# A hybrid recurrent, attention and expert-lookup block on eight cores: one expert per partition and gather, six gathers in flight, a ring of 17 slabs, and padding kept out by seven decay columns per tile

## The diff under test

Second half: a gather now fetches, for each partition (a token and one of two heads), one of that partition's own 16 experts. `expert` and `gate` are 128 x 16 per round and come straight out of `choose`; the spreading, `group`, `rep`, `x_rep`, the two parts of `hn` and `own_row` are gone. The token rows are widened once, by two matmuls, to `x_wide`, 128 x 1024. `w_sel` is the product of `fold` with the activations. The query bias is turned once to columns (`pq_bias`), ahead of the quarters of `o_lru`; ScalarE scales the queries and adds the bias after the turn. All four rounds' queries and scores stand ahead of the first expert output on TensorE; VectorE chooses rounds 0 and 1 ahead of the first dot product, 2 after batch 0 and 3 after batch 2 (`CHOSEN_AFTER`). The gathers have 39 buffers and six semaphores, and each waits for the landing of the one six before it. The ring has 17 places. First half: `ib * real_t` is gone; instead `scan` multiplies seven columns of the decay, the first of each block of 64 tokens after the first, with `carried`, the value of `real_t` at the column before. The file's line numbers move: L468 becomes L457, L1030 becomes L999, L1247 becomes L1216, L1358 becomes L1320.

```diff
+CHOSEN_AFTER = {0: 2, 2: 3}
-RING = 15
+RING = 17
-FRONT_SLOTS, WIDE_SLOTS, RING_SLOTS, ROUT_SLOTS = 10, 2, 3, 2
-ROW_SLOTS = FRONT_SLOTS + WIDE_SLOTS + RING_SLOTS + ROUT_SLOTS
+FRONT_SLOTS, EARLY_SLOTS, WIDE_SLOTS, ROUT_SLOTS, LATE_RING_SLOTS = 10, 8, 2, 2, 12
+FIRST_RING_SLOTS = RING - LATE_RING_SLOTS
+AT_ONCE = FRONT_SLOTS + EARLY_SLOTS + WIDE_SLOTS + FIRST_RING_SLOTS + ROUT_SLOTS
+ROW_SLOTS = AT_ONCE + LATE_RING_SLOTS
+LANES = 6
...
+        def landed(i):
+            return gathered[i % LANES], 16 * (i // LANES + 1)
...
                     sp.wait_ge(lru_done, KB)
-                    sp.dma_start(halves, late_halves).then_inc(halves_loaded, 16)
+                    sp.dma_start(gain_rows, lates.rearrange("(h t) n -> h t n", h=2)[:, 0, :])\
+                        .then_inc(halves_loaded, 16)
                     sp.wait_ge(gated, KB)
+                    sp.dma_start(bias_rows, late_halves).then_inc(halves_loaded, 16)
                     sp.dma_start(keys[:], sub_keys).then_inc(keys_loaded, 16)
-                    sp.dma_start(late[:, 0:N_FIRST], lates).then_inc(late_loaded, 16)
...
                 pool.wait_ge(gate_sig, m + 1)
-                step.chain(pool.tensor_tensor(ib[:, m, :], ib[:, m, :], xc[:, m % PLACES, :], ALU.mult))
-                pool.tensor_tensor(ib[:, m, :], ib[:, m, :], real_t[:], ALU.mult).then_inc(gated, 1)
+                pool.tensor_tensor(ib[:, m, :], ib[:, m, :], xc[:, m % PLACES, :], ALU.mult).then_inc(gated, 1)
...
                         if i >= ROW_SLOTS:
                             pool.wait_ge(*used_by[i - ROW_SLOTS])
+                        elif i >= AT_ONCE:
+                            pool.wait_ge(slab_used, FOLDED_ORDER.index(late_slab(i)) + 1)
+                        if i >= LANES:
+                            pool.wait_ge(*landed(i - LANES))
                         pool.indirect_dma_start(
                             rows_of(i), None, (u_emb, v_emb)[table],
-                            bass.IndirectOffsetOnAxis(expert[:, r, h2, g:g + 1], 0))\
-                            .then_inc(gathered[i % ROW_SLOTS], 16)
+                            bass.IndirectOffsetOnAxis(expert[:, r, GROUPS * h2 + g:GROUPS * h2 + g + 1], 0))\
+                            .then_inc(gathered[i % LANES], 16)
...
             def scan(m):
+                starts = rb[:, m % PLACES, OWN::OWN]
+                dve.wait_ge(square_ready, m + 1)
+                chain(v.tensor_tensor(starts, starts, carried[:], ALU.mult))
...
+            def query_scale(r):
+                for p in range(2):
+                    act.wait_ge(slab_used, DONE[f"pq{r}"] - (p == 0))
+                    a(q_pk[:, p, :], bank[QUERY_BANK[r % 2][p]][:, 0:P], ACT.Copy, scale=rms2[:, 3:4])\
+                        .then_inc(q_ready, 1)
...
+            pe.wait_ge(halves_loaded, 32)
+            pe.wait_ge(gate_sig, KB)
+            for r in range(ROUNDS):
+                for p in range(2):
+                    rows_, at = (gain_rows, LATE["pq"] + P * p) if r == 0 else (bias_rows, QDIM * (r - 1) + P * p)
+                    last = nc.tensor.transpose(bank[BIAS_BANK][:, 4 * r + 2 * p:4 * r + 2 * p + 2],
+                                               rows_[:, at:at + P], ident[0:2, 0:2])
+            last.then_inc(bias_turned, 1)
+            mm(bank[GAIN_BANK][:], bias_rows[:, EYE:EYE + P], gain_rows[:, 0:HALF], start=True, stop=True).then_inc(gain_mm, 1)
             pe.wait_ge(sum_read, READ["g_attn"])
...
+            query_sums(0)
+            query_turns(0)
+            pe.wait_ge(keys_loaded, 16)
+            key_scores(0)
+            pe.wait_ge(hn_ready, 1)
+            for h in range(2):
+                at = slice(OWN * h, OWN * (h + 1))
+                mm(bank[WIDE_BANK[h]][:], fold[at, :], hn[at, :], start=True, stop=True).then_inc(wide_mm, 1)
+            query_sums(1)
+            for r in range(1, ROUNDS):
+                query_turns(r)
+                if r + 1 < ROUNDS:
+                    query_sums(r + 1)
+                key_scores(r)
             for batch in range(2 * ROUNDS):
-                r, h2 = divmod(batch, 2)
-                more = h2 == 0 and r + 1 < ROUNDS
-                if more:
-                    queries(r + 1)
                 expert_outputs(batch)
-                if more:
-                    spread_both(r + 1)
```

More of the change, by code:

```diff
@@ L1024, in expert_dots @@
                     slot = rows_of(i)
[L1025 to L1027 removed]
+                    dve.wait_ge(*landed(i))
+                    if batch == 0 and g == 0:
+                        dve.wait_ge(wide_ready, 2)
                     if g == 0 and batch >= 2:
                         dve.wait_ge(acts_ready, batch - 1)
[L1030 removed]
+                    v.tensor_tensor_reduce(slot, slot, x_wide[:], 1.0, 0.0, ALU.mult, ALU.add,
                                            dots[:, batch % 2, g:g + 1]).then_inc(dot_done, 1)
@@ L1052, in _ @@
+            dve.wait_ge(inv_rms2_ready, 1)
+            v.scalar_tensor_tensor(out=hn[:], in0=h1[:], scalar=rms2[:, 3:4], in1=bank[GAIN_BANK][:],
                                    op0=ALU.mult, op1=ALU.mult).then_inc(hn_ready, 1)
-            query_bias(0, 1)
             dve.wait_ge(mat_loaded, 16)
-            chain(v.tensor_copy(iota_i[:], matof("iota", TOPK)))
+            do(v.tensor_copy(iota_i[:], matof("iota", TOPK)))
+            dve.wait_ge(q_turned, 2)
+            for h in range(2):
+                last = v.tensor_scalar(q_pk_t[:, 1, OWN * h:OWN * (h + 1)], bank[TURN_BANK[1]][:, OWN * h:OWN * (h + 1)],
+                                       pq_bias[:, 2 + h:3 + h], None, ALU.add)
@@ L1056, in _ @@
+            last.then_inc(q_t_other, 1)
             choose(0)
-            experts_out(0)
+            choose(1)
             gates(0)
             for batch in range(2 * ROUNDS):
-                r, h2 = divmod(batch, 2)
-                more = h2 == 0 and r + 1 < ROUNDS
-                if more:
-                    for p in range(2):
-                        query_bias(r + 1, p)
                 expert_dots(batch)
+                if batch == 1:
+                    gates(1)
                 expert_weights(batch)
-                if more:
-                    choose(r + 1)
-                    experts_out(r + 1)
-                    gates(r + 1)
+                if batch in CHOSEN_AFTER:
+                    choose(CHOSEN_AFTER[batch])
+                    gates(CHOSEN_AFTER[batch])
@@ L1284, in _, with query_sums @@
             quarter("out", merged, 1, 1, (1,))
-            def spread_late(i):
-                n = (HALF, QDIM)[i]
-                mm(bank[2 + i][:, 0:n], halves[:, N_ROWS:], halves[:, HALF * i:HALF * i + n], start=True, stop=True)\
-                    .then_inc(late_mm, 1)
-            def queries(r):
-                if r:
-                    pe.wait_ge(q_ready, 2 * r)
-                    pe.wait_ge(rep_ready, 2 * GROUPS)
+            def query_sums(r):
+                if r >= 2:
+                    pe.wait_ge(q_ready, 2 * r - 2)
                 for half_k in range(2):
@@ L1355, in expert_outputs @@
                     i = gather_index(batch, 1, g)
[L1356 removed]
+                    pe.wait_ge(*landed(i))
                     for h in range(2):
```

287 lines of the change are left out of this document (104 added, 183 removed).

## What the kernel has to compute

```python
xn   = rmsnorm(h, g_mix)                      # 512 x 1024
proj = xn @ w_in + b_in                       # lru_x, lru_g, q, k, v, g_lru, g_attn
y_lru  = scan(h_t = a_t*h_{t-1} + mult*(i*xc)) * gelu(lru_g)     # xc: causal conv of lru_x; a, i from block gates
y_attn = sliding-window attention(q, k, v)    # chunks of 64, window 128, sinks
h  = h + (sig(g_lru)*(y_lru @ w_o_lru) + sig(g_attn)*(y_attn @ w_o_attn)) @ w_out
hn = rmsnorm(h, g_ffn)
# peer_ffn, 8 heads:
q = (hn @ w_q + b_q).reshape(T, 8, 2, 128)
s = einsum('thpd,hpkd->thpk', q, sub_keys)    # 2 x 128 scores a head
s_top, i_top = top_k(s, 16)
cand = s_top[:, :, 0, :, None] + s_top[:, :, 1, None, :]
best, pos = top_k(cand, 16);  expert = i_top[0]*128 + i_top[1] at pos;  gates = softmax(best)
act = gelu(einsum('td,thkd->thk', hn, u_emb[expert]))
h  = h + einsum('thk,thkd->td', gates*act, v_emb[expert])
```

## The kernel as it stood

| | |
|---|---|
| median of 3 runs | 416.4 us (415.45 to 416.97) |
| the profiled execution's own time | 413.14 us |
| its span, slowest core (core 0) | 411.3 us; the eight cores 404.1 to 411.3 |
| busy: TensorE, VectorE, ScalarE, GpSimd | 274.6, 255.2, 96.4, 206.2 us |
| moved by the DMA engines | 117.88 MB, of it 67.12 MB by gathers |

### One profiled run, no edit

One profiled execution on the slowest core, in us unless ns is written; L12 is line 12 of the kernel. 1 busy time (PEld: TensorE's weight loads), 2 busy tenths in 40 slices (PEclk: granted clock), 3 DMA queues, 4 the chain that ended last, 5 costly groups with the idle time before them and its releaser, 6 DMA issues.

```text
span 411.3 us, 3659 instructions; the slowest of 8 cores (404.1 to 411.3 us)
## 1 busy us (share of the span) xinstructions
PE 274.6 (67%) x1278; PEld 134.0 (33%) x1278; DVE 255.2 (62%) x508; ACT 96.4 (23%) x147; POOL 206.2 (50%) x165
## 2 busy tenths in 40 slices
PE   5899969789989949868529028536096190357166
PEld 2575443453652425536302003311034020112021
DVE  1964999999999962641098460495900975870450
ACT  3702232167395731254021000111000210000000
POOL 2622180505523520137467587387773775887720
PEclk9599997989999979955657759558577677587769
DMA  7999999845999999929999999989999899999993
GB/s 167 338 337 324 336 316 335 261 146 137 316 320 287 329 334 303 302 80 265 309 310 287 329 286 306 305 253 299 310 336 306 299 263 322 310 292 304 325 330 152
DMA packets 32998, 117.88 MB, mean 287 GB/s; under 512 B 3666, under 2 KB 3922, under 8 KB 32724
## 3 DMA queue, kind: packets, MB, share of 16 engines
q0 software_dynamic: 18432, 67.12, 52.3%
q1 hardware_dynamic: 14548, 50.53, 38.6%
HBM read 117.37 MB, written 0.26 MB: 286 GB/s over the span
## 4 chain that ended last, share of the span: by engine, by line
DVE 43%; PE 26%; issue 10%; POOL 8%; DMA 8%; another core or an unknown queue 3%; ACT 2%; POOLq 0%; SPq 0%; DVEq 0%; ACTq 0%
DVE rows_in L1030 7%; PE bank L1358 6%; PE bank L1306 6%; DMA rows_in<-v_emb,expert 6%; POOL rows_in L468 5%; DVE xc L719 4%; PE bank L1247 3%; DVE rows_rout L1030 2%; DVE ib L740 2%; DVE hn L730 2%; DVE xc L717 2%; PE bank L1113 2%; DMA ib<-x_t 2%; DVE ring L1030 2%
## 5 line engine op out<-in xcount | busy, mean ns | idle before, releaser
L1358 PE MATMUL bank<-rows_in,w_sel 128*64 128x512 f32 x172 | 54.2, 783 | 67.2 <-DVE w_sel L1045 64.2
L468 POOL DMA_INDIRECT rows_in<-u_emb,expert x36 | 44.2, 1228 | 23.7 <-issue 10.4
L405 POOL TENSOR_TENSOR w_lo<-ring,w_hi 128x1024 fp32r<-128x1024 f32 x8 | 22.1, 2765 | 66.1 <-ACT w_hi L485 62.2
L468 POOL DMA_INDIRECT rows_in<-v_emb,expert x43 | 45.3, 1054 | 13.1 <-issue 11.9
L1358 PEld LDWEIGHTS bank<-rows_in,w_sel 128*64 128x64 f32 x172 | 14.3, 178 | 102.0 <-DVE w_sel L1045 66.6
L1030 DVE CUSTOM_DVE_ANT_0 rows_in<-rows_in,x_rep 128x1024 f32<-128x1024 f32 x36 | 41.9, 1222 | 1.1 <-DMA rows_in<-u_emb,expert 1.1
L1135 PE MATMUL bank<-ring,xg_near 128*64 128x512 f32 x128 | 32.2, 650 | 3.7 <-DVE kv L746 3.7
L929 DVE SCALAR_TENSOR_TENSOR q_pk<-bank,rms,late 128x128 f32<-128x128 f32 x8 | 2.8, 350 | 51.4 <-PE bank L1306 39.3
L1306 PE MATMUL bank<-ring,after_lower 128*64 128x128 f32 x256 | 26.2, 335 | 12.0 <-issue 11.8
L605 ACT ACTIVATE acts<-dots 128x8 f32<-128x8 f32 x8 | 1.7, 208 | 108.5 <-DVEq L1033 108.5
L468 POOL DMA_INDIRECT rows_rout<-u_emb,expert x13 | 20.0, 1538 | 13.0 <-DVE dots L1030 8.3
(11 more groups left out here) (240 smaller groups left out, 541.6 us busy)
## 6 DMA issues: line engine op xcount, KB each, us to landing
ring<-slabs SPq DMA_DIRECT2D x74, 512.0 KB, 12.3
x_rep<-slabs SPq DMA_DIRECT2D x8, 512.0 KB, 8.4
ib<-x_t SPq DMA_DIRECT2D x8, 256.0 KB, 8.4
row<-rows SPq DMA_DIRECT2D x1, 1344.0 KB, 24.1
keys<-sub_keys SPq DMA_DIRECT2D x1, 1024.0 KB, 12.9
rows_in<-v_emb,expert POOLq DMA_INDIRECT x43
rows_in<-u_emb,expert POOLq DMA_INDIRECT x36
gw<-gates_w SPq DMA_DIRECT2D x1, 512.0 KB, 17.2
```

Of the source, the lines that this page charges most:

```text
L405: pool.tensor_tensor(w_lo[:, m % 2, :], place(("lru", m)), w_hi[:, m % 2, :].bitcast(F32), ALU.subtract).then_inc(w_lo_ready, 1)
L468: pool.indirect_dma_start(rows_of(i), None, (u_emb, v_emb)[table], bass.IndirectOffsetOnAxis(expert[:, r, h2, g:g + 1], 0))\
L1358: last = mm(bank[OUT_BANK][OWN * h:OWN * (h + 1), :], w_sel[:, batch % 2, g, :], rows_of(i)[:, HALF * h:HALF * (h + 1)], start=(batch == 0 ...
```

## On the chip

Change in run time: -2.6%.

The changed kernel takes 405.84 us (median of 4 runs, 404.22 to 406.95) against 415.92 us before (4 runs, 413.03 to 416.97): a ratio of 0.9737, 95% interval 0.9678 to 0.9795. The prediction said 407.5 us, 400.5 to 415, so 9.0 us of gain where 10.1 were measured. The forecast case happened, but two of its terms were wrong by more than that, in opposite directions.

A forecast was written before the change was run, and what follows sets the result against it. The bound was a 411.3 us span: start, DMA-limited gathers from 180.5 us, and tail. Savings of 3.5, 1.0 and 4.5 us gave 402.3; the same 9.0 off the 416.4 median gave 407.5 us, range 400.5 to 415.

The forecast's parts named there:

- The forecast case: Whole kernel: earlier start, shorter routing and shorter gathers together give 407.5 us, own range 403 to 411; chance 50%.
- The three terms: Span of 411.3 us before the change: 180.5 until the first gather, 226.5 of gathers, 4.3 of tail.
- Term A, VectorE's part: First half: dropping eight GpSimd multiplies saves VectorE 8 us, added products cost 1.8, so 6.2 us earlier.
- Term A, what arrives: End of `o_lru` on TensorE, after waiting for the bias rows: 3.5 us gained, bounds 1 and 6.
- The lower bound: Gain at the end of `o_lru`: at least 1 us, if loads land later still or the clock stays slow.
- the third rival: Bias rows land late, TensorE's wait reduces the first-half gain to nothing: 410.9 us; chance 8%.
- Term B: Routing before the first gather: without the spread over groups it is 1.0 us shorter.
- Term C: Gathers: GpSimd's buffer waits and their dips go, rate 308 GB/s, 4.5 us less than 226.5.
- the wait I counted as a risk: GpSimd's gather wait for the sixth last landing: 8.5 us of queued work against 4.7 needed, not empty on the mean.
- Only the start moves: Gathers: the window holds all engines to the slowest one's pace, cancelling the gain there: 411.9 us; chance 20%.
- The starved case: Gathers: six in flight starve the DMA engines, 287 GB/s, 11.2 us more, 423.1 us; chance 12%.
- The stream is better than any core shows now: Gathers: equal cores at 320 to 325 GB/s, 14.3 us less, 397.6 us; chance 10%.

The follow-up runs named there:

- Experiment 3: GpSimd's eight mask multiplies put back in the kernel whose bias block stands behind the first half of `o_lru`: 405.53 us, 0.9833 of the kernel before.
- the second run of the same kernel: The changed kernel unaltered, measured again on another chip beside the lane and ring variants: 0.9854 of the kernel before.
- experiment 4: The kernel before with one wait added, each gather waiting for the landing of the sixth before it: 404.90 us, 0.9856 of the kernel before.
- The fillers: Eight unread matmuls before the small-load wait, in the kernel with the bias block behind the first half of `o_lru`: 399.14 us, 0.9689 of before.
- experiment 1's second run: The changed kernel with small-load wait, bias transposes and gain matmul moved behind the first half of `o_lru`, measured again: 398.40 us, 0.9659 of before.

## Looking back

### Why the prediction came out right, and where it did not

- *What bounds the kernel.* The three terms hold, and so does the chain. One reading was wrong: core 5's 309 GB/s was taken as "the best that more queue brings". The stretch took in the uneven end. From 200 to 340 us core 5 has 323; its share falls after 385 us.
- *Term A, VectorE's part.* Forecast 6.2 us net; its last product moved 6.65 us on core 0 and 4.81 us on core 6. Experiment 3 puts the multiplies alone at 0.74 us each against the forecast's 1.0. The Trainium skill, page "SBUF — State Buffer", section "SBUF: two separate sides", has the shared ports as an exclusive lock for the whole instruction. By that each multiply could cost VectorE up to its own 1.56 us, an estimate; the measured 0.74 is about half of it, and what the other half lay beside is not shown.
- *Term A, what arrives.* This is the step that failed: "I take 3.5 us gained", and "no slow stretch behind it". On core 0 the end of `o_lru`'s matmuls moved from 155.5 to 152.8, 2.7 us. On core 6, which sets the time, it moved from 155.2 to 156.6, a loss of 1.4 where the lower bound was a gain of 1; over the eight cores the gain is 0.8 on the mean. The order of the work was as forecast: a landing at 141, then 2, 3.9 and 2.7 us for the bias block and the two halves, 149.6. The sizes were not. On core 6 the landing was at 145.0, 4.0 us later; the bias block took 2.9 us, 0.9 more; the two halves 8.7 us, 2.1 more, at a mean granted clock of 0.70. On core 0 the same three are 0.8, 0.9 and 1.5 us. The lower bound had the late load or the slow clock; both came. By the prediction's own test (first gather at 179 us or later refutes term A) it holds on cores 0 and 1 and falls on the other six. It is the third rival's mechanism, beside the forecast's.
- *Term B.* 24.0 us against 25.0 on core 0: 1.0 as forecast. On core 6 a granted clock of 0.81 made 26.6 of it. Cores 2 to 7 have 0.81 there, cores 0 and 1 have 1.00, and in the second run of the same kernel all eight have 1.00 and the first gather is 3.6 us earlier on the mean, 1.5 us of it already there at the end of `o_lru`. What brings 0.81 about no run here shows.
- *Term C.* Forecast 4.5 us, measured 226.5 to 216.3, 10.2 us from slowest core to slowest core; the rest of the span over all cores 7.8 on the mean, between profiles that may differ by their chips. The rate was undervalued: over 185 to 385 us the eight cores have 313 to 324 GB/s, where 308 was taken and 305 to 312 expected, since the row it rested on was core 5's. The mechanism was half right: dips and waits for dot products went. But experiment 4 shows that the wait I counted as a risk does nearly all of it alone.
- *The rivals.* "Only the start moves" had it the wrong way round: the window was to hold all engines to the slowest one's pace, and on core 5 it ended them together at the same rate. The Trainium skill, "DMA: Bandwidth & Descriptors", section "Latency and other measured facts", has engines 7 and 15 as usually slower; an end at shares of 0.09 and 0.03 fits a few slow engines, and no row tells which. The starved case was excluded on the mean by the 8.5 us of queued work, rightly: landing took 8.8 us on core 0 (7.8 to 10.0 by buffer and table), at the lower edge of the 9 to 11 forecast. "The stream is better than any core shows now" came close: its gathers were to take 212.2 us, and they took 212.6 to 217.5, between it and the forecast's 222.0.
- *The sum.* 402.3 us against 403.8: +7.2 us at the start and -5.7 us in the gathers nearly cancel on the slowest core. That is luck: the time was right by more than the terms deserve.

### What to carry to other kernels

Look at the last 20 us of a long stream on every core before taking its mean rate: an uneven end hides in it. Bounding the gathers under way (six of 4 KB rows a partition here, not three) cost one wait and gave 1.4% to a kernel that was otherwise unchanged; doing it for the last 24 alone gave nothing, as other cores set the time. When a small load is waited for on the engine that sets the time, put the wait behind all the work that doesn't need it, and count what the idle time does to the clock behind it. Compare the cores of two kernels in one set: between sets the kernel before itself moved by 4.5 us.

### What was not expected of the hardware

- Matmuls of 64 columns that write the two halves of the output's partitions in turn went through in 0.44 us each: `o_attn` in the kernel before, 28 records, two a matmul, in 6.18 us at 133.77 on core 0. The fillers were as large, wrote one half only and took 0.88 us each. It looks as if two that write different halves run side by side; the halves alone were not varied.
- A long queue of gathers carries slightly more in the middle (core 5 over 200 to 340 us: 323 and 327 with 17 buffers, 325 with 28 lanes, 329 with 12; 314 to 322 with six), and in three of those profiles it ended or narrowed with a share well under 1.
- TensorE idled 3.46 us in experiment 1's second run and had a granted clock of 0.51 over the next 5 us; with fillers in that gap it kept 1.00.
